# Second block's products on the unnormalised residual with the root behind them; a convolution norm's tiles added by VectorE

**Profiler page.** One profiled execution on the slowest core, in us unless ns is written; L12 is line 12 of the kernel. 1 busy time (PEld: TensorE's weight loads), 2 busy tenths in 40 slices (PEclk: granted clock), 3 DMA queues, 4 the chain that ended last, 5 costly groups with the idle time before them and its releaser, 6 DMA issues.

```text
span 3516.9 us, 51831 instructions
## 1 busy us (share of the span) xinstructions
PE 3384.4 (96%) x21526; PEld 2969.1 (84%) x21526; DVE 2052.2 (58%) x4167; ACT 661.5 (19%) x1561; POOL 182.8 (5%) x140
## 2 busy tenths in 40 slices
PE   8999999998999989999999999999999999999998
PEld 5877755787888878879999999987899998887898
DVE  3487553465553167655897675534575766435574
ACT  2101341002221021232121111023111111032111
POOL 0000000013543300000000000000000000000000
PEclk9999999999999999999999999999999999999999
DMA  5244001222223325413444444432345444433343
GB/s 229 78 168 168 24 25 60 96 84 72 88 93 126 126 102 205 167 34 136 151 170 162 153 166 146 156 120 96 133 169 169 143 163 145 149 120 104 137 168 121
DMA packets 65609, 450.19 MB, mean 128 GB/s; under 512 B 7136, under 2 KB 10336, under 8 KB 13792
## 3 DMA queue, kind: packets, MB, share of 16 engines
q1 hardware_dynamic: 65376, 446.88, 36.5%
HBM read 445.80 MB, written 1.05 MB: 127 GB/s over the span
## 4 chain that ended last, share of the span: by engine, by line
PE 91%; DVE 5%; ACT 2%; DMA 1%; issue 1%; SPq 0%; DVEq 0%; ACTq 0%
PE bank L1199 61%; PE bank L915 14%; PE bank L1027 3%; PE bank L1442 2%; PE bank L965 2%; PE bank L1047 1%; DVE conv_sum L2441 1%; PE bank L983 1%; PE bank L1072 1%; PE bank L1484 1%; PE bank L1154 1%; PE bank L1132 1%; DMA weight_ring<-w_q 0%; PE bank L1143 0%; PE bank L1337 0%
## 5 line engine op out<-in xcount | busy, mean ns | idle before, releaser
L1199 PE MATMUL bank<-normed,weight_ring 128*128 128x128 f32 (+1 forms) x5472 | 765.5, 297 | 20.1 <-DVE normed L2802 9.9
L1199 PEld LDWEIGHTS bank<-normed,weight_ring 128*128 128x128 f32 x5472 | 710.4, 193 | 69.2 <-issue 36.5
L1199 PE MATMUL bank<-normed,mixer_small 128*128 128x128 f32 (+1 forms) x3040 | 385.1, 281 | 3.6 <-DVE normed L2823 3.6
L1199 PEld LDWEIGHTS bank<-normed,mixer_small 128*128 128x128 f32 x3040 | 364.4, 192 | 9.4 <-issue 4.6
L915 PE MATMUL bank<-normed,weight_ring 128*128 128x256 f32 (+1 forms) x1088 | 295.2, 421 | 0.4 <-ACT region_a L1717 0.3
L1199 PE MATMUL bank<-region_a,weight_ring 128*128 128x128 f32 (+1 forms) x2128 | 294.5, 293 | 0.6 <-DVE region_a L2396 0.6
L1199 PEld LDWEIGHTS bank<-region_a,weight_ring 128*128 128x128 f32 x2128 | 272.1, 192 | 16.7 <-issue 7.1
L915 PEld LDWEIGHTS bank<-normed,weight_ring 128*128 128x128 f32 x1088 | 200.1, 190 | 75.3 <-issue 54.1
L1199 PE MATMUL bank<-turned,weight_ring 128*128 128x256 f32 (+1 forms) x944 | 199.0, 353 | 0.0
L1199 PEld LDWEIGHTS bank<-turned,weight_ring 128*128 128x128 f32 x944 | 163.6, 190 | 18.4
L1199 PE MATMUL bank<-region_a,mixer_small 128*128 128x128 f32 (+1 forms) x1232 | 160.5, 282 | 0.0
(11 more groups left out here) (310 smaller groups left out, 4695.4 us busy)
## 6 DMA issues: line engine op xcount, KB each, us to landing
weight_ring<-w_ada SPq DMA_DIRECT2D x48, 1024.0 KB, 5.3
weight_ring<-w_up SPq DMA_DIRECT2D x44, 1024.0 KB, 4.8
weight_ring<-w_f1up SPq DMA_DIRECT2D x44, 1024.0 KB, 4.9
weight_ring<-w_f2up SPq DMA_DIRECT2D x44, 1024.0 KB, 4.9
weight_ring<-w_gt SPq DMA_DIRECT2D x32, 1024.0 KB, 4.8
weight_ring<-w_qk SPq DMA_DIRECT2D x24, 1024.0 KB, 4.9
weight_ring<-w_v SPq DMA_DIRECT2D x20, 1024.0 KB, 4.8
weight_ring<-w_pj SPq DMA_DIRECT2D x16, 1024.0 KB, 4.8
```

What stands on the lines that cost most here:

```text
L1199: mm = nc.tensor.matmul(bank[u.bank][:, pair.columns(p)], lhs(k), rhs(k), start=begins and p in pair.opens and k == 0, stop=ends and p in ...
```

**Starting point.**

| | before |
|---|---|
| time, median of 3 runs | 3521.1 us (3520.24 to 3524.75) |
| the profiled execution's own time | 3518.65 us |
| its span | 3516.9 us |
| TensorE (PE) busy | 3384.4 us, 96% |
| weight loads (PEld) busy | 2969.1 us, 84% |
| VectorE (DVE) busy | 2052.2 us, 58% |
| ScalarE (ACT) busy | 661.5 us, 19% |
| chain that ended last | PE 91%, DVE 5%, ACT 2%, DMA 1%, issue 1% |
| mean granted TensorE clock | 0.982 |

**Reference program.**

```python
def rms_norm(x, gain):
    xf = x.astype(jnp.float32)
    y = xf * lax.rsqrt(jnp.mean(xf * xf, axis=-1, keepdims=True) + NORM_EPS)
    return (y * gain.astype(jnp.float32)).astype(x.dtype)

def swiglu(x, wg, wu, wd):
    return (jax.nn.silu(x @ wg) * (x @ wu)) @ wd

    # second block, for each of two layers
    x = x + 0.5 * rms_norm(swiglu(rms_norm(x, g_ffn1_pre[l]), ...), g_ffn1_post[l])
    mixed = hybrid_mixer(rms_norm(x, g_mix_pre[l]), ...)
    x = x + rms_norm(mixed, g_mix_post[l])
    x = x + 0.5 * rms_norm(swiglu(rms_norm(x, g_ffn2_pre[l]), ...), g_ffn2_post[l])

    # convolution of the first block
    h = dwconv(a * jax.nn.sigmoid(g), dw_w, dw_b)
    return jax.nn.silu(layernorm(h, ln_w, ln_b)) @ w_o
```

**Modification.** The second block's first products after a norm take the residual times the norm's gain, written by ScalarE. The squares go to a buffer of their own, VectorE adds them to two tiles, and the two multiplications with ones stand behind the first pair of products. The reciprocal root is multiplied into the results: in the feed-forward parts by one VectorE operation for each pair, in the mixer by tables of the rotation, by operations on four of the pairs, and by a normed copy (`hnorm2`) for the value and gate products. In the convolution's norm VectorE adds the four tiles, and the four squares, to one, and one multiplication with ones is left of each four. The diff, cut to its core:

```diff
-    def paired(self, name, n, h):
+    def paired(self, name, n, h, norm=None):
 
         for j in range(n):
             self.pair_in(name, h, j, True)
+            if norm and j == 0:
+                self.take_units(norm, 1)
...
+        hnorm2, sq2, rope_t = cut(turned_t, 0, KD, SEQ), cut(turned_t, 2048, KD, SEQ), cut(turned_t, 2048, 2, SEQ)
...
-                            column_sums(f"lnm{l}", ones, [cacc[:, m, c0:NT] for m in range(CK)], [[conv_done]] + [[]] * 3)
+                            column_sums(f"lnm{l}", ones, [lsq[:, 0, c0:NT]], [[conv_done]])
                         if h * QT + t == VARIANCE_AT:
-                            column_sums(f"lnv{l}", ones, [lsq[:, m, c0:NT] for m in range(CK)], [[lsq_ready]] * CK)
+                            column_sums(f"lnv{l}", ones, [lsq[:, 0, c0:NT]], [[lsq_summed]])
...
+            def pre_sums(name, l):
+
+                column_sums(name, ones, [sq2[:, 0, :], sq2[:, 1, :]], [[pre_sum], []], l)
+
             def ffn(f, l):
-                norm_sums(f"f{f}pre", X0, l)
                 base = (DEPTH + 2 * l + f - 1) * (FK + 3 * KD // 2) + 12 * (l + f - 1)
 
                 for j, b in enumerate(plan.blocks[f"f{f}up"]):
                     act = Halves(hn, lambda k: hn[:, k, 0:P], lambda k: hn[:, 4 + k, 0:P], lambda k: hn[:, k, P:2 * P],
                                  0, KD // 2, X0, P, up_wait if j == 0 else lambda what, k: None)
                     seven(b, (base + j) % SUM_RING, plan.pairs[f"f{f}up"][j], KD // 2, act, sums_made, sums_used, True, True, l)
+                    if j == 0:
+                        pre_sums(f"f{f}pre", l)
...
-                norm_sums("mpre", X0, l)
...
                     seven(b, (base + j) % SUM_RING, plan.pairs["qk2"][j], KD // 2, act, sums_made, sums_used, True, True, l)
+                    if j == 0:
+                        pre_sums("mpre", l)
+                pe.wait_ge(hnorm2_ready, T.next(hnorm2_ready, KD // 2))
...
-                                                  hn[:, k, X0 + t * P:X0 + (t + 1) * P], cols[:, k],
+                                                  hnorm2[:, k, t * P:(t + 1) * P], cols[:, k],
...
-                    mm = product(bank[u.bank][:, 0:SEQ], b, g % 2 * KD + half * n, hn, X0, NT, n, half * n, half == 0, half == 1)
+                    mm = product(bank[u.bank][:, 0:SEQ], b, g % 2 * KD + half * n, hnorm2, 0, SEQ, n, half * n, half == 0, half == 1)
...
+            def pre_gain(name, l, p):
+
+                for k in (2 * p, 2 * p + 1):
+                    a_(hn[:, k, X0:NT], res[:, k, X0:NT], ACT.Copy, scale=p2(l, name, k)).then_inc(h2_ready, 1)
+
+            def pre_square(p):
+                a_(sq2[:, 2 * p:2 * p + 2, :], res[:, 2 * p:2 * p + 2, X0:NT], ACT.Square).then_inc(pre_sq, 1)
...
                 else:
+                    table(EXP_LN)
                     for p in range(KD // 2):
                         first_product(pairs, p)
+                        if p:
+                            act.wait_ge(res1_ready, A.next(res1_ready))
+                            pre_gain("f1pre", 0, p - 1)
+                            pre_square(p - 1)
 
             def layer2(l):
-                def pre(name):
-                    squares(lambda k: res[:, k, X0:NT], X0, lambda k: act.wait_ge(res_ready, A.next(res_ready)), sq_ready)
+                def pre(name, first_pair):
+                    done = KD // 2 - 1 if name == "f1pre" and l == 0 else 0
+                    A.next(res_ready, 2 * done)
+                    for p in range(done, KD // 2):
+                        act.wait_ge(res_ready, A.next(res_ready, 2))
+                        pre_gain(name, l, p)
+                    for p in range(done, KD // 2):
+                        pre_square(p)
+                    first_pair()
                     rstd_of(plan.units[name][0], SEQ, D, rstd[:, X0:NT], rstd_ready, l)
 
                 def post(name, raw):
...
                     table(SILU)
                     units = plan.units[name]
                     for j in range(FK):
-                        first_product(j, units[2 * j], units[2 * j - 4] if j >= 2 else None)
-                        emptied(act, units[2 * j + 1], l)
+                        if j:
+                            first_product(j, units[2 * j], units[2 * j - 4] if j >= 2 else None)
+                        act.wait_ge(mix_scaled, A.next(mix_scaled))
                         if j >= 2:
                             act.wait_ge(hid2_ready, A.next(hid2_ready))
                         a_(fsil[:, j % 2, 0:SEQ], mix2[:, j % 2, 0:SEQ], ACT.Silu).then_inc(silu_ready, 1)
...
-                pre("f1pre")
+                pre("f1pre", lambda: first_product(0, plan.units["f1up"][0], None))
...
 
                 w = NT - c0
+                own(tap_step[CK - 1])
+                both = step(v.tensor_tensor(lsq[:, 0:2, c0:NT], cacc[:, 0:2, c0:NT], cacc[:, 2:4, c0:NT], ALU.add))
+                own(both)
+                v.tensor_tensor(lsq[:, 0, c0:NT], lsq[:, 0, c0:NT], lsq[:, 1, c0:NT], ALU.add).then_inc(conv_done, 1)
                 u = plan.units[f"lnm{l}"][0]
                 full_bank(u)
                 for m in range(CK):
                     x = cacc[:, m, c0:NT]
                     v.scalar_tensor_tensor(x, bank[u.bank][:, 0:w], -1.0 / CONV, x, ALU.mult, ALU.add).then_inc(lnx_ready, 1)
                 v.tensor_copy(mark, one).then_inc(bank_free[u.bank], 1)
+                dve.wait_ge(lsq_ready, V.next(lsq_ready, CK))
+                own(step(v.tensor_tensor(lsq[:, 0:2, c0:NT], lsq[:, 0:2, c0:NT], lsq[:, 2:4, c0:NT], ALU.add)))
+                v.tensor_tensor(lsq[:, 0, c0:NT], lsq[:, 0, c0:NT], lsq[:, 1, c0:NT], ALU.add).then_inc(lsq_summed, 1)
                 dve.wait_ge(lnr_ready, V.next(lnr_ready))
                 for m in range(CK):
...
-                            if k < TAPS - 1 or m < CK - 1:
-                                tap_step[m] = step(ins)
-                            else:
-                                ins.then_inc(conv_done, 1)
+                            tap_step[m] = step(ins)
...
-                def pre(gain):
-                    dve.wait_ge(rstd_ready, V.next(rstd_ready))
+                def pre(t3=None):
+
+                    if V.made.get("h2_ready", 0) == V.taken.get("h2_ready", 0):
+                        first_halves_of_residual()
+                    V.taken["h2_ready"] = V.made["h2_ready"]
+                    halves(*hn_halves, h2_ready, V.made["h2_ready"], 2, t3)
                     own_residual()
-                    for k in range(KD):
-                        if k == KD // 2 + 1:
-                            halves(*hn_halves, h2_ready, V.made["h2_ready"] - 1, 1)
-                        v.scalar_tensor_tensor(hn[:, k, X], res[:, k, X], p2(l, gain, k), rstd[:, X], ALU.mult, ALU.mult
-                                               ).then_inc(h2_ready, 1)
-                        V.sent(h2_ready)
+                    for p in range(KD // 2):
+                        dve.wait_ge(pre_sq, V.next(pre_sq))
+                        if p:
+                            if p > 1:
+                                own(last)
+                            ins = v.tensor_tensor(sq2[:, 0:2, :], sq2[:, 0:2, :], sq2[:, 2 * p:2 * p + 2, :], ALU.add)
+                            if p < KD // 2 - 1:
+                                last = step(ins)
+                            else:
+                                ins.then_inc(pre_sum, 1)
+
+                def first_halves_of_residual():
+                    V.sent(h2_ready, KD)
+                    halves(*hn_halves, h2_ready, V.made["h2_ready"] - KD // 2, 1)
+
+                def times_rstd(x):
+                    return v.tensor_tensor(x, x, rstd[:, X].unsqueeze(1).to_broadcast([P, 2, SEQ]), ALU.mult)
 
...
+                    rescaled(True)
+
+                def rescaled(norm_follows):
...
+                    if norm_follows:
+                        first_halves_of_residual()
                     add(KD - 2, last)
 
                 def up(name):
...
-                    halves(*hn_halves, h2_ready, V.made["h2_ready"], 2)
...
                         mix_x(units[2 * j], units[2 * j + 1], mix2[:, j % 2, :])
+                        if j == 0:
+                            dve.wait_ge(rstd_ready, V.next(rstd_ready))
+                        dve.wait_ge(bank_free[units[2 * j + 1].bank], count(units[2 * j + 1], 0, l) + 1)
+                        times_rstd(mix2[:, j % 2, :].rearrange("p (a c) -> p a c", a=2)).then_inc(mix_scaled, 1)
...
-                emptied(dve, units[-1], l)
+                    r = rstd[:, X]
+                    if j == 0:
+                        dve.wait_ge(rstd_ready, V.next(rstd_ready))
+                    elif j <= KD // 2:
+                        k = slice(2 * j - 2, 2 * j)
+                        v.tensor_tensor(hnorm2[:, k, :], hn[:, k, X], r.unsqueeze(1).to_broadcast([P, 2, SEQ]), ALU.mult
```

(39 more changed lines are left out.)

**Estimate beforehand.** TensorE was taken to bound the stretches that change. Six second-block norms at 28 us plus the convolution's norm at 8 us save 36 us, giving a forecast of 3485 us, range 3472 to 3500.

**Effect.** Change in run time: -1.1%.

The changed kernel takes 3483.26 us in the median of 4 runs (3478.73 to 3485.86), the kernel before 3521.88 us (3520.24 to 3524.75) beside it: a ratio of 0.9889, 95% interval 0.9874 to 0.9904, that is 38.6 us faster.

The account below looks back on a forecast made before the run.

Parts of the forecast that it names:

- When the first products can start and what they then follow: Layer 0's mixer norm: products start at 2171.2 us, then follow ScalarE's gains (last 2175.2) and VectorE's differences (second 2175.9).
- The end of that pair, seven products and the two sums behind them: Layer 0's mixer norm: after the second difference, four products of about 1 us to 2180.1, two sums to 2181.0.
- the lower clock: Second block's norms: a little less gain where TensorE comes out of the wait slowed, as 5.38 us for sums suggests.
- 5 us for each of six norms, 28 us in all: Second block: each norm's first pair ends about 5 us earlier (2181.0 against 2186.0 in layer 0's mixer), 28 us in all.
- A little more for the first: Second block's first norm: gains a little more than 5 us, because its residual is ready in parts.
- The convolution's norm, 8 us: One tile for four to the ones, twice a layer: 2.7 us twice in layer 0, about half in layer 1.
- VectorE idles there: Convolution's norm: VectorE is idle in that stretch, where the change has it add tiles and squares; no separate size given.
- The added work on VectorE costs nothing: Up pairs: 0.68 us more for each of 88, about 1.6 us free in 6.2, so no wait should end on it.
- The way to slower that was named: VectorE paces 88 up pairs at 7.0 us, not 6.2: some 67 us more, 3552 us; chance of slower 0.03.

**Why the prediction was right, and which of its terms were off.**

The forecast was 3485 us, 3472 to 3500; the kernel took 3483.26 us, 38.6 us (1.1%) less than before. The main cause of the gain is that the first products behind each of the second block's six norms no longer wait for the root, so that TensorE's sums of squares need not stand in front of them and could be cut from eight multiplications to two without lengthening a wait. With the products ahead of the root and the convolution changed, but all eight sums kept, the kernel took 3498.40 us, 22.9 us less than before; the six multiplications fewer in each norm gave the other 15.1 us. The convolution's part alone gave 7 to 8 us (3514.86 against 3523.24 us, ratio 0.9980, 0.9971 to 0.9989). So about 15 us are the root's place (with the gains on ScalarE that go with it), 15 the ones behind it, and 8 the convolution. The first of these is what is left of the 22.9 us when the convolution's part is taken off, so with that part's interval of 3.9 to 10.2 us it is 13 to 19. The first two belong together: cutting the ones in the kernel before, with the root still in front and VectorE's additions behind the residual's last add, made it 13.7 us slower (3534.95 us).

Point by point:

- **When the first products can start and what they then follow.** Forecast for layer 0's mixer norm: first product at 2171.2 us, last gain (ScalarE's residual tiles times the gain) 2175.2, second difference (VectorE's, of the token halves) 2175.9. Measured, with the 14.16 us by which that stretch came earlier added: 2171.25, 2175.12 and 2175.89. The whole chain was read from rows of the same operations at the same size in the kernel before.
- **The end of that pair, seven products and the two sums behind them.** Forecast 2181.0 us, measured 2182.5. This step failed in its size: it let the last four products follow the second difference at once, at about 1 us each. They did take 4.2 us (2163.10 to 2167.31 in the changed kernel), but they started at 2177.26 by the same shift and not at 2175.9. TensorE was still on the product before them: it had stood 3.5 us ahead of the pair, the granted clock was 0.50, and the two products ahead of the four took 1.83 and 1.71 us from start to start, where a product took 0.9 at the full clock. With filler multiplications that held the clock at 1.00, the four waited for the second difference, and the stretch ended at 2180.7 by the same measure, close to the forecast. The forecast had named the lower clock, but given it no number.
- **5 us for each of six norms, 28 us in all.** Measured 3.5 to 5.6 us, 29.0 in all. That the total came out so near is in part luck. The norm from which the 5 us were read gave only 3.5; the last four norms gave 4.4 to 5.6, since their eight sums had taken 6.05 to 6.21 us before, where the norm that was read took 5.38, and since their last four products took 3.6 to 4.0 us in place of 4.2. "A little more for the first" missed: the first norm gave 4.6 us, less than the mean of 4.8. Its first product did start as soon as the block ahead was done, but the second waited 2.29 us for the first difference. That difference reads the first four tiles alone, whose gains were done at 1921.29 us; VectorE's program has it behind the residual's last add, so it ran only at 1941.73 us. An earlier place for it was not tried.
- **The convolution's norm, 8 us.** Put alone into the kernel before, it gave 7.0 us by the ratio (3.9 to 10.2). From the first sum to the second the traces show 13.79 us before and 11.22 after in layer 0, about three quarters of one sum's 3.60 us, as forecast, and 12.09 and 10.86 in layer 1. Counted for both sums of both layers that is 7.6 us, an estimate from these four stretches. "VectorE idles there" holds in layer 0, where its additions ended 2.3 us ahead of the first sum; in layer 1 TensorE waited 0.45 us for them.
- **The added work on VectorE costs nothing.** VectorE is busy for 100.46 us of 120 in the up products in place of 88.26, TensorE for 120.00 in both. Without the 88 multiplications the kernel took 3485.05 us, within 2 us of the changed kernel's time, so no wait that they end shows in the time. The way to slower that was named, VectorE pacing those pairs, would have needed it busy for the whole of a pair; it stayed at 84%. (Its price, 88 pairs at 0.8 us more, is 70 us by the figures given, not 67.)

What stays open is the first block's share. In the traces its end came 9.5 us earlier, but it moves by 5 us between executions of the same instructions, and the runs give the convolution 3.9 to 10.2 us.

**What to carry to other kernels.**

A factor that is the same for all features of a token can be multiplied in behind a product, so the product starts as soon as its other operand is there; look for it wherever the engine that bounds the kernel waits for a statistic, and price the new start by the rows of the same operations in the old trace. Once the statistic has left the path, see whether it can be made cheaper on the bounding engine by moving work to an engine beside it that shows idle time in that stretch. Here that gave 15.1 us behind the products; ahead of them the same saving became a longer wait, and the kernel took 13.7 us more.

**What the runs showed of the hardware.**

After 3.5 us in which TensorE waited, the granted clock was 0.50, the lower of its two levels (1.2 GHz), and eight instructions of 128 columns started 0.214 us apart (2161.39 to 2163.10 us); at the full clock sixteen of them started 0.112 us apart (2165.52 to 2167.31). The Trainium skill, page "TensorE: Matmul & The Clock Gate", section "Wait — 56ns, not 53.3ns?", has 106.7 and 55.6 ns from start to start for 128 columns; the trace shows twice each for these float32 instructions, and so the same ratio.

What I had not expected is how little this was worth. Seven filler multiplications of 0.46 us kept the clock at 1.00 over the whole of layer 0's mixer norm, where it had been 0.69 in the mean from 2157 to 2168 us, and that norm became 1.7 us shorter: the faster products then waited for ScalarE's gains and VectorE's differences. With such fillers in five of the six norms the kernel took 3481.19 us, 2.1 us less than the changed kernel, where I had expected 8 to 11, and by the ratio to the kernel before nothing (0.9890 and 0.9889). In the two second feed-forward parts the clock was 0.50 later instead (2493 to 2495 us in layer 0, behind fillers from 2485.80 to 2488.99), and these norms became 0.5 us longer. In the kernel before with two sums in place of eight, the root still in front, TensorE stood for 8.5 us ahead of layer 0's mixer norm's sums, and the sums and the first products behind them ran at 0.50; how much of the 13.7 us by which that kernel is slower is the clock's was not tried.
